# State mixer's front: VectorE copies six gate tiles from PSUM to float32 buffers, ScalarE's silu reads them, head transposes move into the first projection

## The chip, the cores and the metric

The kernel runs on the eight cores of one Trainium2 chip. Each core has TensorE (matmuls out of SBUF into PSUM), ScalarE (activation functions), VectorE, GpSimd (here it issues the loads of the weights and does some products) and SyncE (it issues the other transfers). Every core runs the same program on 1280 tokens of its own, and no core waits for another. The metric is the device time of the slowest core in microseconds (us); the median of the runs shown of the kernel before is 2640.45 us.

## The reference, cut to what matters

Four layers; layers 0 and 2 have the state mixer, layers 1 and 3 a Fourier mixer, and each is followed by an MLP. The change lies in the state mixer alone:

```python
def ssd_mixer(h, n_seg, h0_f, h0_b, w_in, conv_w, conv_b, dt_bias, a_log, d_skip, norm_w, w_out):
    b, L, _ = h.shape
    proj = h @ w_in
    z = proj[..., :D_INNER]                       # 2048 gate channels
    xbc = proj[..., D_INNER:D_INNER + D_XBC]      # 3072 channels: x, B, C
    dt_raw = proj[..., D_INNER + D_XBC:].reshape(b, L, 2, N_HEADS)
    xbc = jax.nn.silu(centred_dwconv(xbc, conv_w, conv_b, n_seg))
    ...
    dt = jax.nn.softplus((dt_raw + dt_bias).astype(jnp.float32))
    y_f, hf = ssd_scan(xs, dt[:, :, 0], A[0], Bm, Cm, h0_f)   # chunks of 128 tokens
    ...
    y = y.reshape(b, L, D_INNER) * jax.nn.silu(z)
    return rmsnorm(y, norm_w) @ w_out, hf, hb
```

Inside the scan, `dA = dt * A` is summed along each chunk (`cs`) and over it (`tot`), and tables of exponentials of both are made per head.

## The kernel before, in words

Activations lie with channels on the 128 partitions and 1280 tokens along the row. Each engine has a program of its own, written in the order in which it runs (`pe_program`, `act_program`, `dve_program`, `pool_program`, `sp_program`); they meet at counted semaphores. `S["zz"]` says that TensorE has finished a gate tile, `S["sz"]` that ScalarE has made its silu. An engine that waits holds all that stands behind it in its program.

PSUM holds two large buffers, `PA[0]` and `PA[1]` (1536 float32 columns each), and two small ones, `PM[0]` and `PM[1]` (512 columns). A tile of 128 output channels takes 24 matmuls (eight steps of 128 input channels, each over 512, 512 and 256 tokens), all in one `PA`, and tiles alternate between the two. So a tile can begin only when the tile two before it has been read out of its `PA`.

The front of the state mixer is this, in TensorE's order:

- `first_two` makes gate tiles 0 and 1 and the dt products (into `PM`), as the normed input arrives.
- Gate tile 2, `z(2)`. Then the first chunk sums: four matmuls with triangular constants into `PM`, which need the dt chain (`dAh`, `dAl`) of ScalarE and VectorE.
- `z(3)`. Then the second chunk sums (with ones), once ScalarE has copied the first out of `PM`.
- `z(4)`, then `z(5, heads_between)`: between the steps of tile 5 stand six groups of transposes of the head tables (`heads`), which VectorE copies out of `PM` (L1444).
- 24 projections `project(t)` of x, B and C. ScalarE opens the convolution of each (L1107), VectorE adds its two outer taps (L1253), ScalarE closes it. In layer 0 the first sixteen have 16 matmuls of the adaLN maps ahead of them. Projections 0 and 1 take over the `PA` of gate tiles 4 and 5, projection 2 that of projection 0.
- Gate tiles 6 to 15 come behind the projections.

ScalarE's order in the front: exp, ln and the copy of the dt chain, silu 0 and 1 (L1062, out of PSUM into `ygT`), two copies of the first chunk sums, an exp of them (`e_offk`), silu 2, the exps and logs of the tables, four small copies, silu 3, 4 and 5. VectorE's order: the dt adds out of `PM`, `dA`, `dAl`, two copies of the second chunk sums (L1422), the table products, the head tables (`cshl`, `nuhl`), the head copies, the edge weights, then the convolutions.

Weights come through five slots: GpSimd issues the load of tile n as soon as TensorE has released tile n - 5.

Of the kernel before, what the change touches and what calls it, by code (L numbers as in the profile page):

```python
# [7 lines left out]
F32 = mybir.dt.float32  # L8
BF16 = mybir.dt.bfloat16
AF = mybir.ActivationFunctionType  # L10
ALU = mybir.AluOpType

T = 1280
# [28 lines left out]
    "m1", "rt", "h1T", "m2h", "m2", "x",  # L42
    "cdft", "Ya", "Yv", "ldft", "fTa", "fTv", "fo", "fta",
    "dt_mm", "dtv", "dta", "cum", "cuma", "cumv", "tabv", "taba", "hl_tr", "hlT",
    "zz", "sz", "pj", "tma", "cva", "cvv", "cvs", "tr", "tm", "cbm", "cbt",
    "seg", "lt", "mt", "ydone", "Y", "dg", "hz", "hbf", "ob", "yo", "xw", "kc", "hb", "ho",
    "yg", "sqg", "sqg_mm", "gln", "gst", "gbc", "gcp", "st_x",
    "yn", "wo", "to", "outf",
# [3 lines left out]
def emit(before, now):  # L52
# [25 lines left out]
    with contextlib.ExitStack() as st:  # L78
# [3 lines left out]
        def tick(name, *event, by=1):  # L82
            total[name] = total.get(name, 0) + by
            now[(name,) + event] = total[name]
            return by

        def at(name, *event):
            return before.get((name,) + event, 1)
# [15 lines left out]
        def alloc(name, elems, dt, pat=None, **kw):  # L104
            o = off[0]
            off[0] = o + (elems * (4 if dt == F32 else 2) + 63) // 64 * 64
            assert off[0] <= ARENA, (name, off[0])
            return place(name, o, elems, dt, pat, **kw)
# [17 lines left out]
        ones_b = cb[:, CB_ONES:CB_ONES + 128]  # L126
# [38 lines left out]
        shin = alloc("shin", 128, F32)  # L165
        R1 = off[0]

        xTt = [alloc("xTt%d" % q, T, BF16) for q in range(3)]
        BgT = [alloc("BgT%d" % q, T, BF16) for q in range(2)]
        cvb = [rstd, alloc("cv1", T, F32)]  # L170
# [296 lines left out]
        def pe_program(pe):  # L467
            tile = [0]

            def mm(out, lhsT, rhs, start, stop):  # L470
                return pe.matmul(out, lhsT, rhs, start=start, stop=stop, skip_group_check=True)  # L471
# [185 lines left out]
            def ssd(i):  # L657
# [25 lines left out]
                def z(zt, between=None):  # L683
                    if zt % 2 == 0:
                        zw[0], zw[1] = weights(8, 256)
                    if 2 <= zt < 6 or zt >= 8:
                        pe.wait_ge(S["sz"], at("sz", j, zt - 2))
                    elif zt >= 6:
                        pe.wait_ge(S["cvv"], at("cvv", j, 22 + zt - 6, "n"))
                    linear(zt % 2, zw[1], (zt % 2) * 128, 8, 0, hT, True, True,  # L690
                           between=between).then_inc(S["zz"], tick("zz", j, zt))
                    if zt % 2 == 1:
                        release(zw[0], "zz", j, zt)


                z(2)
                for d in range(2):
                    outv = PM[d][:, 0:320].rearrange("p (c h) -> p c h", c=10)
                    pe.wait_ge(S["dtv"], at("dtv", j, "dAl"))
                    mm(outv, tri[d], dAh[:, :, d * 32:(d + 1) * 32], True, False)  # L700
                    mm(outv, tri[d], dAl[:, :, d * 32:(d + 1) * 32], False, True).then_inc(S["cum"], tick("cum", j, d, 0))
                z(3)
                for d in range(2):
                    outv = PM[d][:, 0:320].rearrange("p (c h) -> p c h", c=10)
                    pe.wait_ge(S["cuma"], at("cuma", j, d))
                    mm(outv, ones_b, dAh[:, :, d * 32:(d + 1) * 32], True, False)
                    mm(outv, ones_b, dAl[:, :, d * 32:(d + 1) * 32], False, True).then_inc(S["cum"], tick("cum", j, d, 1))
                def heads(u):

                    w, (c0, n4) = u // 3, QUADS[u % 3]  # L710
# [11 lines left out]
                    if ki >= 2:  # L722
                        heads(ki - 2)

                z(4)
                z(5, heads_between)

                def project(t, wide, col0):
                    if t < 2:
                        pe.wait_ge(S["sz"], at("sz", j, 4 + t))  # L730
                    else:
                        pe.wait_ge(S["cvv"], at("cvv", j, t - 2, "n"))

                    if i == 0 and t < 16:
                        ada(0, 8 + t, t % 2)

                    def between(ki):
                        if t >= 3:
                            to_tm_between(t - 3, ki)

                    if wide:
                        loaded_w[:] = weights(8, wide)
                    linear(t % 2, loaded_w[1], col0, 8, 0, hT, True, True, between=between).then_inc(S["pj"], tick("pj", j, t))
# [205 lines left out]
        def act_program(act):  # L949
# [91 lines left out]
            def ssd(i):  # L1041
# [13 lines left out]
                normed(q, mods[i % 2], 0, (5, 10), (7, 13) if i else (4, 12))  # L1055

                def sz(zt):
                    act.wait_ge(S["zz"], at("zz", j, zt))
                    if zt >= 14:

                        act.wait_ge(S["hl_tr"], at("hl_tr", j, 5))
                    act.activation(out=ygT[:, zt, :], in_=PA[zt % 2][:, 0:T], func=AF.Silu).then_inc(S["sz"], tick("sz", j, zt))  # L1062

                if j:
                    act.wait_ge(S["st_x"], at("st_x", j))
# [8 lines left out]
                copy(dAh, dA).then_inc(S["dta"], tick("dta", j, "dAh"))  # L1074
                sz(0)
                sz(1)
                for d in range(2):
                    act.wait_ge(S["cum"], at("cum", j, d, 0))
                    outv = PM[d][:, 0:320].rearrange("p (c h) -> p c h", c=10)
                    copy(cs[:, d], outv).then_inc(S["cuma"], tick("cuma", j, d))  # L1080
                act.wait_ge(S["cuma"], at("cuma", j, 1))
                act.activation(out=e_offk, in_=cs, func=AF.Exp).then_inc(S["taba"], tick("taba", j, "eoff"))

                sz(2)
                act.wait_ge(S["cumv"], at("cumv", j, 1))
                act.activation(out=kcd, in_=tot, func=AF.Exp).then_inc(S["taba"], tick("taba", j, "kcd"))
                act.wait_ge(S["tabv"], at("tabv", j, "t1"))
# [13 lines left out]
                def conv_open(t):  # L1101
                    g, r = t // 6, t % 6
                    ct = (g * 4 + r, 16 + g, 20 + g)[0 if r < 4 else r - 3]
                    act.wait_ge(S["pj"], at("pj", j, t))
                    if t >= 2:
                        act.wait_ge(S["cvs"], at("cvs", j, t - 2))
                    act.activation(out=cvb[t % 2], in_=PA[t % 2][:, 0:T], func=AF.Identity, bias=convb[:, ct:ct + 1],  # L1107
                                   scale=convw[:, ct, 1:2]).then_inc(S["cva"], tick("cva", j, t))
# [142 lines left out]
        def dve_program(dve):  # L1251
# [3 lines left out]
            def tt(out, in0, in1, op):  # L1255
                return dve.tensor_tensor(out=out, in0=in0, in1=in1, op=op)  # L1256
# [42 lines left out]
            def normed(q, i, half, a_off, tail, cuts):  # L1299

                mb = mods[i % 2]
                if q:
                    tail(0)
                for p in range(24):
                    for r in range(1, 3):
                        if q and p == cuts[r - 1]:
                            tail(r)
                    k, (cols, u, width) = p % 8, part_of(p // 8)
                    if p == 0:
                        dve.wait_ge(S["mods"], at("mods", i, half))  # L1310
                    if k == 0:
                        dve.wait_ge(S["rstd"], at("rstd", q, p // 8))
                    if p >= 4:
                        dve.wait_ge(S["hT"], at("hT", q, p - 4))
                    stt(tmod[p % 4][:, 0:width], x[:, k, cols], mb[:, a_off + k, u:u + 1], rstd[:, cols],
                        ALU.mult, ALU.mult).then_inc(S["tf"], tick("tf", q, p))
# [8 lines left out]
            def mlp_tail(i):  # L1325

                def tail(r):
                    dve.wait_ge(S["m2"], at("m2", i, 7, r))
                    residual_last(nmlp(i) + 1, r, PA[1], mods[i % 2], 40)

                return tail
# [59 lines left out]
            def ssd(i):  # L1391
# [8 lines left out]
                kfb = rows[:, RW_KF:RW_KF + 20].rearrange("p (d c) -> p d c", d=2).unsqueeze(3).to_broadcast([128, 2, 10, 32])  # L1400
                ncut = rows[:, RW_CUT:RW_CUT + 19]
                normed(q, i, 0, 48, mlp_tail(i - 1), (5, 10))
                if j:
                    dve.wait_ge(S["st_x"], at("st_x", j))
                dve.wait_ge(S["dt_mm"], at("dt_mm", j))
# [10 lines left out]
                dve.wait_ge(S["dtv"], at("dtv", j, "dA"))  # L1416
                tt(dAl, dA, dAh, ALU.subtract).then_inc(S["dtv"], tick("dtv", j, "dAl"))
                dve.memset(shin, 1.0 / 32.0)
                for d in range(2):
                    dve.wait_ge(S["cum"], at("cum", j, d, 1))  # L1420
                    outv = PM[d][:, 0:320].rearrange("p (c h) -> p c h", c=10)
                    dve.tensor_copy(out=tot[:, d], in_=outv).then_inc(S["cumv"], tick("cumv", j, d))  # L1422
# [6 lines left out]
                tt(kcd, kcd, kfb, ALU.mult).then_inc(S["tabv"], tick("tabv", j, "kcd"))  # L1429
                dve.wait_ge(S["taba"], at("taba", j, "t1"))  # L1430
                tt(wst, t1, dt_dch, ALU.mult).then_inc(S["tabv"], tick("tabv", j, "wst"))
                dve.wait_ge(S["taba"], at("taba", j, "ldt"))
                tt(negu, t1, cs, ALU.subtract).then_inc(S["tabv"], tick("tabv", j, "negu"))
                dve.wait_ge(S["tabv"], at("tabv", j, "negu"))
# [6 lines left out]
                for u in range(6):  # L1441
                    dst, (c0, n4) = (cshlT, nuhlT)[u // 3], QUADS[u % 3]
                    dve.wait_ge(S["hl_tr"], at("hl_tr", j, u))
                    dve.tensor_copy(out=dst[:, c0 * 128:(c0 + n4) * 128],  # L1444
                                    in_=PM[u % 2][:, 0:n4 * 128]).then_inc(S["hlT"], tick("hlT", j, u))

                def edge(ap):

# [310 lines left out]
```

## Time and profile before

| what | value |
|---|---|
| median of 3 runs | 2640.45 us |
| profiled execution | 2639.3 us |
| its slowest core, from the first to the last instruction | 2637.8 us |
| the eight cores | 2621.7 to 2637.8 us |
| TensorE busy (matmuls) | 2420.1 us, 92% |
| VectorE busy | 1138.6 us, 43% |
| ScalarE busy | 1027.8 us, 39% |
| GpSimd busy | 381.0 us, 14% |
| mean granted clock of TensorE, slowest core | 0.974 |

The span is that of the slowest core, core 1, whose trace all rows below come from; the 1.5 us between it and the execution's time lie around the program. The busy shares are means over stages of different kinds, so what a front of 37 us does is read from that front. Times in the rows count from the start of the span.

### The profile page before, as it was taken

The page shows a single profiled execution, that of the slowest core. Times are in us where ns is not written, and L with a number is a line of the kernel's source. Part 1 is how long each engine was busy: PE and PEld are TensorE (multiplying, and loading weights), DVE is VectorE, ACT ScalarE, POOL GpSimd, SP SyncE. Part 2 cuts the span into 40 slices and gives each one's busy share as a digit, 9 for nine tenths or more (in the row PEclk, how much of TensorE's full clock was granted, in tenths as well). Part 3 has the DMA queues.
Part 4 walks back from the last instruction along what each step waited for, and adds up shares of the span by engine and source line. Part 5 has one row for each costly group of instructions (what it writes and reads, how often), then busy time and mean ns, then how long its engine had stood idle before and what let it go on. Part 6 is the DMA issues. An engine that isn't in the chain of part 4 may idle for free.

```text
span 2637.8 us, 45155 instructions; the slowest of 8 cores (2621.7 to 2637.8 us)
## 1 busy us (share of the span) xinstructions
PE 2420.1 (92%) x17114; PEld 1317.4 (50%) x17114; DVE 1138.6 (43%) x1515; ACT 1027.8 (39%) x1399; POOL 381.0 (14%) x470
## 2 busy tenths in 40 slices
PE   2799899999999889999988988999999997989998
PEld 1455455544555434455545545555455552445554
DVE  0466388745321323432136727775633114163213
ACT  2566477624220323421045746774322004152201
POOL 1010355200111000011000025540011100000000
PEclk9899899999999999999999999999999998999999
DMA  9284322134666401466632223211266642023333
GB/s 191 47 144 75 73 81 74 58 64 81 113 119 113 82 39 27 86 113 128 138 76 49 49 49 94 97 66 49 49 121 119 120 75 86 1 49 65 57 64 96
DMA packets 69039, 215.89 MB, mean 82 GB/s; under 512 B 7776, under 2 KB 10208, under 8 KB 68832
## 3 DMA queue, kind: packets, MB, share of 16 engines
q0 software_dynamic: 42912, 151.28, 33.2%
q1 hardware_dynamic: 25920, 61.74, 6.8%
q8 instruction: 144, 2.36, 0.4%
q14 instruction: 63, 0.52, 0.1%
HBM read 332.78 MB, written 31.46 MB: 138 GB/s over the span
## 4 chain that ended last, share of the span: by engine, by line
PE 82%; ACT 5%; DVE 5%; issue 4%; DMA 3%; DVEq 0%; ACTq 0%; SPq 0%; POOL 0%; POOLq 0%
PE pa L471 77%; PE pm L471 5%; DMA arena<-xT 2%; DVE arena L1256 2%; DVE arena L1253 2%; ACT arena L989 1%; ACT arena L1204 1%; DVE arena L1381 1%; DMA arena<-ssd_w_zx 1%; ACT arena L951 1%; ACT arena L1107 0%; ACT arena L1189 0%; ACT arena L970 0%; DVE pm L1256 0%; ACT arena L1062 0%
## 5 line engine op out<-in xcount | busy, mean ns | idle before, releaser
L471 PE MATMUL pa<-arena 128*128 128x512 bf16 (+4 forms) x14802 | 2301.1, 315 | 126.2 <-ACT arena L1054 27.1
L471 PEld LDWEIGHTS pa<-arena 128*128 128x128 bf16 (+1 forms) x14802 | 1211.3, 100 | 1132.1 <-issue 294.2
L1256 DVE TENSOR_TENSOR arena<-arena 128x1024 bf16<-128x1024 bf16 (+5 forms) x448 | 401.5, 908 | 444.3 <-ACT arena L1003 368.5
L1253 DVE SCALAR_TENSOR_TENSOR arena<-pa,arena 128x1279 f32<-128x1279 f32 (+3 forms) x164 | 203.5, 1255 | 469.9 <-PE pa L471 435.4
L1003 ACT ACTIVATE arena<-pa 128x1280 f32<-128x1280 f32 x128 | 157.9, 1237 | 392.1 <-PE pa L471 392.1
L471 PE MATMUL pm<-arena 128*128 128x2 bf16 (+3 forms) x2312 | 223.8, 216 | 82.3 <-DVE pm L1256 22.0
L958 ACT ACTIVATE arena<-arena 128x1280 bf16<-128x1280 f32 x56 | 71.0, 1268 | 565.9 <-DVE arena L1253 476.2
L398 POOL TENSOR_TENSOR arena<-arena 128x512 bf16<-128x512 bf16 x160 | 207.7, 1301 | 308.9 <-PE pm L471 286.3
L951 ACT ACTIVATE arena<-pm 128x512 bf16<-128x512 f32 (+3 forms) x354 | 203.1, 592 | 97.3 <-PE pm L471 95.4
L1189 ACT ACTIVATE arena<-pa 128x512 bf16<-128x512 f32 x320 | 189.6, 599 | 124.1 <-PE pa L471 119.2
L1256 DVE TENSOR_TENSOR arena<-pa,arena 128x512 bf16<-128x512 f32 (+4 forms) x308 | 185.3, 613 | 112.8 <-PE pa L471 77.8
L1253 DVE SCALAR_TENSOR_TENSOR arena<-arena 128x512 f32<-128x512 f32 (+4 forms) x294 | 186.2, 689 | 82.7 <-ACT arena L1023 33.0
L471 PEld LDWEIGHTS pm<-arena 128*128 128x128 bf16 x2312 | 123.9, 98 | 178.9 <-issue 138.7
L378 POOL DMA_DIRECT2D arena<-ada_w x96 | 50.9, 531 | 794.7 <-PE pm L471 577.7
L378 POOL DMA_DIRECT2D arena<-mlp_w x128 | 68.0, 532 | 569.2 <-PE pa L471 517.8
L1256 DVE TENSOR_TENSOR pm<-pm,arena 128x512 f32<-128x512 f32 x128 | 88.9, 695 | 94.2 <-ACT arena L951 93.4
L989 ACT ACTIVATE arena<-arena 128x512 bf16<-128x512 f32 (+1 forms) x192 | 109.2, 639 | 6.3 <-DVE arena L1253 5.8
L1107 ACT ACTIVATE arena<-pa,arena 128x1280 f32<-128x1280 f32 x48 | 68.0, 1418 | 63.7 <-PE pa L471 63.7
L1062 ACT ACTIVATE arena<-pa 128x1280 bf16<-128x1280 f32 x32 | 39.2, 1237 | 66.6 <-PE pa L471 66.5
L1120 ACT ACTIVATE arena<-arena 128x1280 bf16<-128x1280 f32 x48 | 60.4, 1259 | 5.3 <-DVE arena L1256 5.3
L1384 DVE CAST arena<-pa 128x1280 bf16<-128x1280 f32 x8 | 11.9, 1492 | 113.9 <-PE pa L471 113.9
L378 POOL DMA_DIRECT2D arena<-ssd_w_zx x32 | 17.0, 531 | 238.3 <-PE pa L471 189.8
(42 smaller groups left out, 304.4 us busy)
## 6 DMA issues: line engine op xcount, KB each, us to landing
arena<-mlp_w POOLq DMA_DIRECT2D x128, 512.0 KB, 7.1
arena<-ada_w POOLq DMA_DIRECT2D x96, 512.0 KB, 5.2
st_out<-arena SPq DMA_DIRECT2D x80, 256.0 KB, 2.1
arena<-ssd_w_zx POOLq DMA_DIRECT2D x32, 512.0 KB, 5.9
arena<-xT SPq DMA_DIRECT2D x16, 640.0 KB, 12.4
arena<-ssd_w_out POOLq DMA_DIRECT2D x16, 512.0 KB, 9.3
arena<-dftA SPq DMA_DIRECT2D x16, 512.0 KB, 7.3
x_spill<-arena SPq DMA_DIRECT2D x8, 640.0 KB, 8.2
```

Of the source, the lines that this page charges most:

```text
L378: pool.dma_start(out=slots[:, n % NSLOT, 0:src.shape[1]], in_=src).then_inc(S[w], tick(w, by=16))
L398: pool.tensor_tensor(out=h8(xwt[d][n % 2]), in0=h8(x_tm[g][:, c, :]), in1=perhead(wst, d, c, g), op=ALU.mult).then_inc(S["xw"], tick("xw", ...
L471: return pe.matmul(out, lhsT, rhs, start=start, stop=stop, skip_group_check=True)
L951: return act.activation(out=out, in_=in_, func=AF.Copy)
L958: act.activation(out=sqb[k % 2], in_=x[:, k, :], func=AF.Square).then_inc(S["sq"], tick("sq", q, k))
L989: act.activation(out=hT[:, k, cols], in_=tmod[p % 4][:, 0:width], func=AF.Identity, bias=mb[:, b_off + k, u:u + 1]).then_inc(S["hT"], tick ...
L1003: act.activation(out=rt[ft % 2], in_=PA[ft % 2][:, 0:T], func=AF.Relu).then_inc(S["rt"], tick("rt", i, ft))
L1107: act.activation(out=cvb[t % 2], in_=PA[t % 2][:, 0:T], func=AF.Identity, bias=convb[:, ct:ct + 1], scale=convw[:, ct, 1:2]).then_inc(S["c ...
L1120: act.activation(out=out, in_=cvb[t % 2], func=AF.Silu).then_inc(S["cvs"], tick("cvs", j, t))
L1189: act.activation(out=LT[v % 2][:, d * 512:(d + 1) * 512], in_=SEG[d], func=AF.Exp).then_inc(S["lt"], tick("lt", j, u))
L1253: return dve.scalar_tensor_tensor(out=out, in0=in0, scalar=scalar, in1=in1, op0=op0, op1=op1)
L1256: return dve.tensor_tensor(out=out, in0=in0, in1=in1, op=op)
```

## The change

VectorE gets a new step, `keep_z`: it copies a finished gate tile (0 to 5) out of `PA` into one of three float32 buffers in SBUF, `zraw`, and ticks a new semaphore `S["zc"]`. A fourth copy waits for the silu of the first, and so on. TensorE's gate tiles 2 to 5 and projections 0 and 1 wait for the copy instead of the silu. ScalarE's silu 0 to 5 read `zraw`. The buffers lie where the convolution's buffers lie later.

The order of the programs changes too. On TensorE the first chunk sums stand behind `z(3)`, the second inside `z(4)` after its fifth step, and the six groups of head transposes go from tile 5 into projection 0. On ScalarE silu 2 goes ahead of the copies of the chunk sums. The convolution of projection 1 waits for silu 5. The transfers and their queues are not touched.

```diff
+        zraw = [place("zraw%d" % q, R1 + q * T * 4, T, F32) for q in range(3)]
...
-                    if 2 <= zt < 6 or zt >= 8:
+                    if 2 <= zt < 6:
+                        pe.wait_ge(S["zc"], at("zc", j, zt - 2))
+                    elif zt >= 8:
                         pe.wait_ge(S["sz"], at("sz", j, zt - 2))
...
+                def chunk_sums(part, lhsT):
+                    for d in range(2):
+                        outv = PM[d][:, 0:320].rearrange("p (c h) -> p c h", c=10)
+                        if part:
+                            pe.wait_ge(S["cuma"], at("cuma", j, d))
+                        else:
+                            pe.wait_ge(S["dtv"], at("dtv", j, "dAl"))
+                        mm(outv, lhsT[d], dAh[:, :, d * 32:(d + 1) * 32], True, False)
+                        mm(outv, lhsT[d], dAl[:, :, d * 32:(d + 1) * 32], False, True).then_inc(
+                            S["cum"], tick("cum", j, d, part))
+
                 z(2)
-                for d in range(2):
...
                 z(3)
-                for d in range(2):
...
+                chunk_sums(0, tri)
+                z(4, lambda ki: chunk_sums(1, (ones_b, ones_b)) if ki == 4 else None)
+                z(5)
...
-                z(4)
-                z(5, heads_between)
-
                 def project(t, wide, col0):
                     if t < 2:
-                        pe.wait_ge(S["sz"], at("sz", j, 4 + t))
+                        pe.wait_ge(S["zc"], at("zc", j, 4 + t))
...
                     def between(ki):
+                        if t == 0:
+                            heads_between(ki)
...
                 def sz(zt):
-                    act.wait_ge(S["zz"], at("zz", j, zt))
+                    if zt < 6:
+                        act.wait_ge(S["zc"], at("zc", j, zt))
+                    else:
+                        act.wait_ge(S["zz"], at("zz", j, zt))
...
-                    act.activation(out=ygT[:, zt, :], in_=PA[zt % 2][:, 0:T], func=AF.Silu).then_inc(S["sz"], tick("sz", j, zt))
+                    act.activation(out=ygT[:, zt, :], in_=zraw[zt % 3] if zt < 6 else PA[zt % 2][:, 0:T],
+                                   func=AF.Silu).then_inc(S["sz"], tick("sz", j, zt))
...
                 sz(0)
                 sz(1)
+                sz(2)
                 for d in range(2):
                     act.wait_ge(S["cum"], at("cum", j, d, 0))
...
-                sz(2)
                 act.wait_ge(S["cumv"], at("cumv", j, 1))
...
+                    if t == 1:
+                        act.wait_ge(S["sz"], at("sz", j, 5))
...
+                def keep_z(zt):
+                    dve.wait_ge(S["zz"], at("zz", j, zt))
+                    if zt >= 3:
+                        dve.wait_ge(S["sz"], at("sz", j, zt - 3))
+                    dve.tensor_copy(out=zraw[zt % 3], in_=PA[zt % 2][:, 0:T]).then_inc(S["zc"], tick("zc", j, zt))
+
+                keep_z(0)
+                keep_z(1)
...
                 dve.memset(shin, 1.0 / 32.0)
+                keep_z(2)
+                keep_z(3)
...
                 tt(wst, t1, dt_dch, ALU.mult).then_inc(S["tabv"], tick("tabv", j, "wst"))
+                keep_z(4)
                 dve.wait_ge(S["taba"], at("taba", j, "ldt"))
...
+                    if u == 1:
+                        keep_z(5)
```

In order, on VectorE in the first mixer's front, from the last normed rows to the head tables. `pa0` and `pa1` are the large PSUM buffers, `pm0` and `pm1` the small ones, `arena` is SBUF. Before:

```order
L1253 SCALAR_TENSOR_TENSOR arena<-arena 128x256 [waits s_hT] x7
L1256 TENSOR_TENSOR arena<-pm0,arena 128x512 [waits s_dt_mm,s_ld_rows]
L1256 TENSOR_TENSOR arena<-pm1,arena 128x128
L1253 SCALAR_TENSOR_TENSOR arena<-arena 128x640 [waits s_dta]
L1256 TENSOR_TENSOR arena<-arena 128x640 [waits s_dta,s_dtv]
L1418 MEMSET arena 128x128
L1422 COPY arena<-pm0 128x320 [waits s_cum]
L1422 COPY arena<-pm1 128x320 [waits s_cum]
```

The same place after:

```order
L1266 SCALAR_TENSOR_TENSOR arena<-arena 128x256 [waits s_hT] x7
L1420 COPY arena<-pa0 128x1280 [waits s_zz]
L1420 COPY arena<-pa1 128x1280 [waits s_zz]
L1269 TENSOR_TENSOR arena<-pm0,arena 128x512 [waits s_dt_mm,s_ld_rows]
L1269 TENSOR_TENSOR arena<-pm1,arena 128x128
L1266 SCALAR_TENSOR_TENSOR arena<-arena 128x640 [waits s_dta]
L1269 TENSOR_TENSOR arena<-arena 128x640 [waits s_dta,s_dtv]
L1439 MEMSET arena 128x128
L1420 COPY arena<-pa0 128x1280 [waits s_zz]
L1420 COPY arena<-pa1 128x1280 [waits s_zz,s_sz]
L1445 COPY arena<-pm0 128x320 [waits s_cum]
L1445 COPY arena<-pm1 128x320 [waits s_cum]
```

Two copies now stand ahead of the dt adds, and two between the dt chain and the copies of the chunk sums; the fourth waits for a silu as well as for its tile.

On TensorE in the same front, around the first chunk sums. Before they follow gate tile 2, which ends in the first row, and gate tile 3 follows them:

```order
L471 MATMUL pa0<-arena 128x256
L471 MATMUL pm0<-arena 128x320 [waits s_dtv]
L471 MATMUL pm0<-arena 128x320
L471 MATMUL pm1<-arena 128x320 [waits s_dtv]
L471 MATMUL pm1<-arena 128x320
L471 MATMUL pa1<-arena 128x512 [waits s_sz]
```

After, they follow gate tile 3, and gate tile 4 follows them:

```order
L472 MATMUL pa1<-arena 128x256
L472 MATMUL pm0<-arena 128x320 [waits s_dtv]
L472 MATMUL pm0<-arena 128x320
L472 MATMUL pm1<-arena 128x320 [waits s_dtv]
L472 MATMUL pm1<-arena 128x320
L472 MATMUL pa0<-arena 128x512 [waits s_w1,s_zc]
```

The sums moved back by a tile, and the tile behind them waits for VectorE's copy (`s_zc`; `s_w1` is the weights' arrival) where the other waited for ScalarE's silu (`s_sz`).

On ScalarE in the same front, from the copies of the first chunk sums to the first convolution. Before:

```order
L951 ACTIVATE arena<-pm1 128x320 [waits s_cum]
L1082 ACTIVATE arena<-arena 128x640 [waits s_cuma]
L1062 ACTIVATE arena<-pa0 128x1280 [waits s_zz]
L1086 ACTIVATE arena<-arena 128x640 [waits s_cumv]
L1088 ACTIVATE arena<-arena 128x640 [waits s_tabv]
L1090 ACTIVATE arena<-arena 128x640 [waits s_tabv]
```

After:

```order
L958 ACTIVATE arena<-pm1 128x320 [waits s_cum]
L1094 ACTIVATE arena<-arena 128x640 [waits s_cuma]
L1097 ACTIVATE arena<-arena 128x640 [waits s_cumv]
L1099 ACTIVATE arena<-arena 128x640 [waits s_tabv]
L1101 ACTIVATE arena<-arena 128x640 [waits s_tabv]
```

Silu 2 left its place between the exponentials of the tables.

## Rows read from the trace of the kernel before

**Rows 1.** Waits, whole kernel: engine, line waited for: us in total, times, longest.

```profile
PE pa L471 <- ACT arena L1062: 25.3, 6, 7.3
```

**Rows 2.** Waits of TensorE from 80 to 270 us.

```profile
PE pa L471 <- ACT arena L1062: 12.7, 3, 7.3
PE pa L471 <- DMA arena<-ssd_w_zx: 3.4, 2, 2.2
```

**Rows 3.** Stretches: us, busy us of PE, PEld, DVE, ACT, POOL (instructions), clock, DMA share, GB/s.

```profile
81.00:118.20 37.20, 24.49 (x125) 12.75 (x125) 12.10 (x21) 19.88 (x24) 1.58 (x3) 0.82 0.24 43
118.20:205.00 86.80, 82.83 (x768) 50.83 (x766) 59.57 (x104) 53.16 (x56) 13.24 (x25) 1.00 0.81 138
...
1368.00:1405.00 37.00, 24.36 (x124) 12.69 (x124) 12.05 (x21) 19.89 (x24) 1.58 (x3) 0.82 0.17 29
```

**Rows 4.** Timeline, TensorE, first mixer: start us, us, instructions [idle before <- releaser].

```profile
80.38 0.63 PE L471 MATMUL pm<-arena 128*128 128x64 bf16 x16
...
88.34 6.26 PE L471 MATMUL pa<-arena 128*128 128x512 bf16 x24 [7.33 <-ACT arena L1062]
...
94.43 0.71 PE L471 MATMUL pm<-arena 128*128 128x320 bf16 x4
...
94.98 4.49 PE L471 MATMUL pa<-arena 128*128 128x512 bf16 x24
...
99.30 0.71 PE L471 MATMUL pm<-arena 128*128 128x320 bf16 x4
...
109.88 3.36 PE L471 MATMUL pa<-arena 128*128 128x512 bf16 x9 [4.86 <-ACT arena L1062]
...
116.82 0.70 PE L471 MATMUL pa<-arena 128*128 128x512 bf16 x3
...
117.59 0.70 PE L471 MATMUL pa<-arena 128*128 128x512 bf16 x3
...
118.24 9.62 PE L471 MATMUL pa<-arena 128*128 128x2 bf16 x80
...
128.28 6.91 PE L471 MATMUL pa<-arena 128*128 128x2 bf16 x65 [0.42 <-DVE arena L1253]
...
151.64 1.78 PE L471 MATMUL pa<-arena 128*128 128x512 bf16 x9 [2.15 <-DMA arena<-ssd_w_zx]
```

**Rows 5.** Timeline, VectorE and ScalarE, first mixer's front.

```profile
81.19 0.89 DVE L1256 TENSOR_TENSOR arena<-pm,arena 128x512 f32<-128x512 f32 x2 [2.54 <-PE pm L471]
...
85.66 1.28 ACT L1062 ACT_TABLE_LOAD   x1
85.81 0.82 DVE L1256 TENSOR_TENSOR arena<-arena 128x640 bf16<-128x640 f32 x1 [1.00 <-ACT arena L951]
...
86.95 2.37 ACT L1062 ACTIVATE arena<-pa 128x1280 bf16<-128x1280 f32 x2
...
94.97 0.77 ACT L951 ACTIVATE arena<-pm 128x320 f32<-128x320 f32 x2 [5.65 <-PE pm L471]
...
99.84 0.89 DVE L1422 COPY arena<-pm 128x320 f32<-128x320 f32 x2 [13.06 <-PE pm L471]
...
102.94 1.56 DVE L1256 TENSOR_TENSOR arena<-arena 128x640 f32<-128x640 f32 x2 [0.48 <-ACT arena L1086]
```

**Rows 6.** Timeline, TensorE, second mixer's front.

```profile
1375.29 6.20 PE L471 MATMUL pa<-arena 128*128 128x512 bf16 x24 [7.26 <-ACT arena L1062]
...
1414.66 6.11 PE L471 MATMUL pa<-arena 128*128 128x512 bf16 x33 [0.75 <-DVE arena L1253]
```

**Rows 7.** Four lines' own views: duration ns min/median/max, first and last start us, forms.

```profile
L1384 DVE CAST arena<-pa x8: 1491/1492/1492, 971.5 to 2295.4; 128x1280 bf16<-128x1280 f32 x8
...
L1422 DVE COPY arena<-pm x4: 480/486/492, 99.8 to 1387.1; 128x320 f32<-128x320 f32 x4
...
L1062 ACT ACTIVATE arena<-pa x32: 1231/1237/1239, 87.0 to 1578.4; 128x1280 bf16<-128x1280 f32 x32
...
L1120 ACT ACTIVATE arena<-arena x48: 1257/1259/1270, 129.3 to 1530.0; 128x1280 bf16<-128x1280 f32 x48
```

More of the change, by code:

```diff
@@ L44 @@
     "dt_mm", "dtv", "dta", "cum", "cuma", "cumv", "tabv", "taba", "hl_tr", "hlT",
-    "zz", "sz", "pj", "tma", "cva", "cvv", "cvs", "tr", "tm", "cbm", "cbt",
+    "zz", "zc", "sz", "pj", "tma", "cva", "cvv", "cvs", "tr", "tm", "cbm", "cbt",
     "seg", "lt", "mt", "ydone", "Y", "dg", "hz", "hbf", "ob", "yo", "xw", "kc", "hb", "ho",
@@ L693, in z @@
                         release(zw[0], "zz", j, zt)
-                z(2)
-                for d in range(2):
[L698 to L701, printed above, removed]
-                z(3)
-                for d in range(2):
[L704 to L707, printed above, removed]
+                def chunk_sums(part, lhsT):
[8 more added lines that the diff above has]
+                            S["cum"], tick("cum", j, d, part))
+                z(2)
+                z(3)
+                chunk_sums(0, tri)
+                z(4, lambda ki: chunk_sums(1, (ones_b, ones_b)) if ki == 4 else None)
+                z(5)
                 def heads(u):
```

## The prediction

> **What bounds the kernel now.** I read the waits first, over the whole kernel. One entry there belongs to the edited code alone: TensorE stood still 25.3 us, in six stops, behind L1062, ScalarE's silu of a gate tile [rows 1]. Next come the waits of the first mixer: 12.7 us in three stops, the longest 7.3 us, beside 3.4 us behind the weights [rows 2]. Then the stretches: from 81.0 to 118.2 us TensorE is busy 24.5 of 37.2 us at a mean granted clock of 0.82, while ScalarE is busy 19.9 us and VectorE 12.1 us; the second mixer gives the same picture from 1368 to 1405 us [rows 3]. In the stretch behind it TensorE is busy 82.8 of 86.8 us at clock 1.00. So in these two fronts no engine is full. A chain over three engines sets the end there, and at each link TensorE waits.
>
> The timeline shows the links [rows 4, 5]. Gate tiles 0 and 1 and the dt matmuls end at 81.01 us (80.38 plus 0.63). Tile 2 wants the PSUM buffer of tile 0, so it wants silu 0. On ScalarE that stands behind the dt tables and a table load (85.66 us), and starts at 86.95 us; tile 2 starts at 88.34 us, 7.33 us late. After that stop the clock is at its lower level (1.2 GHz) at first: tile 2's 24 matmuls take 6.26 us, where tile 3 goes from 94.98 to 99.30 us, 4.32 us, at the upper level (2.4 GHz). The second large stop, 4.86 us ahead of tile 5 at 109.88 us, waits for silu 3 behind the second half of the tables, and the clock falls again. The first projection starts at 118.24 us, the third at 128.28 us.
>
> **What the change removes.** TensorE waits for VectorE's copies instead, six per mixer. The matmuls stay the same, so the new front is the matmuls at full pace plus what waits are left. Pace, from the rows: a tile 4.32 us; a group of chunk sums 0.55 us (94.43 to 94.98); the 16 adaLN matmuls in a layer-0 projection 0.49 us (80 matmuls in 9.62 us, less two tiles, halved); four head transposes 0.23 us (a step of three matmuls with them takes 0.77 us, 116.82 to 117.59, without them 0.54, an eighth of 4.32), so 1.15 us for all twenty [rows 4].
>
> **What a copy costs.** The trace has no 128x1280 copy to float32. Its nearest rows on VectorE: the cast of the same shape out of PSUM takes 1.49 us, the float32 copy of 320 columns 0.486 us, which scaled by columns gives 1.94 us [rows 7]. I take 1.5 us, since a fixed part that is in the small copy is paid once; the end of 1.94 us is kept for the range. Below, ScalarE's own read of such a tile takes 1.24 us [rows 7]. Twelve copies are 18 us of VectorE in stretches where it is idle two thirds of the time, so only their place in its queue can matter.
>
> ScalarE's silu now reads SBUF. The nearest rows are its silu out of PSUM, 1.237 us, and out of SBUF at the same shape, 1.259 us [rows 7]: 0.02 us more, twelve times, off the path. The Trainium skill's page "VectorE: DVE Perf Modes" (section Specifications) speaks against this division: VectorE sits closer to SBUF, ScalarE closer to PSUM, and the change has each read the other's memory. The trace agrees in sign; by the rule alone one would expect a loss, and by the rows it comes to 0.26 us in all, which the sum leaves out.
>
> **The new waits, one by one (first mixer).** Behind each copy stands the rest of VectorE's queue, so I follow both.
> - Tile 0 ends about 79.6 us (tile 1's part and the dt matmuls lie behind it), copy 0 at 81.2: tile 2 starts 0.3 us after the dt matmuls. Copy 1 follows to 82.7, ahead of the dt adds, which stood at 81.19 us [rows 5]; the dt chain is 1.6 us late. It took 5.44 us to the low half of dA (81.19 to 86.63), so it is done at 88.2 us. The chunk sums that want it now come after tile 3, at 90.0: covered by 1.8 us.
> - Copy 2 runs 88.4 to 89.9, copy 3 from 90.2 to 91.7 (it needs silu 0, done about 89.8). Tile 4 wants copy 2 at 90.6, tile 5 wants copy 3 at 95.4: covered.
> - The second chunk sums sit inside tile 4, after its fifth step, at 93.3 us. They want ScalarE's copies of the first sums, now behind three silus: load 1.28 us from 87.3, three silus of 1.185 us (two took 2.37), two copies 0.77 [rows 5], so 92.9. Covered by 0.4 us.
> - The tables then run from VectorE's copies of the sums at 94.0 us. Before, the third table product ended 4.66 us after that point (99.84 to 104.50) with a table load of 1.28 us in between, which falls away since no silu comes there any more; so 97.4 to 98.1, copy 4 to 99.7. The first projection wants it at 99.8 us: covered by 0.1 us. The first head transpose wants the first head table, about 101.4, at 102.0: covered by 0.5 us.
> - Copy 5 is put between the second and third of the head copies. The fifth group of transposes waits for the third copy, and TensorE stops 0.9 us.
> - The first convolution on VectorE begins behind the last head copy and the edge weights, about as late as its input; the third projection waits 0.9 us for it, where it waited 0.42 us [rows 4].
>
> Sum from the end of the dt matmuls to the third projection: 0.3 + 4 x 4.32 + 2 x 0.55 + first projection (0.49 + 4.32 + 1.15 + 0.9) + second (0.49 + 4.32) + 0.9 = 31.25 us, against 47.27 before (81.01 to 128.28): **16.0 us** saved. The second mixer has no adaLN matmuls, and with 0.5 us more wait at the convolution it needs 30.8 us against 46.63 (1368.03, which is 1375.29 less its wait of 7.26, to 1414.66 [rows 6]): **15.8 us**. Together 31.8 us. All cores run the same program and none waits for another, so the slowest core gets it too.
>
> If the copy is 1.94 us, copies 0, 4 and 5 each stand 0.4 us later on the path and the covers of 0.1 to 0.5 us are gone: some 2 us a mixer, 28 us saved. If the waits left over (0.9 and 0.9) are not there, it is 35 us.
>
> **Rivals.**
> - *The weights of layer 0 take the gain back.* In its projections the DMA engines are busy 0.81 of the time [rows 3], and TensorE already waited 3.4 us for weights [rows 2]. If the stream, not TensorE, sets the end there, only the second mixer gains: 2639.3 - 15.8 = 2623.5. For it: that share. Against it: each fetch is released by a matmul group that now comes 16 us earlier too, and during the front the share is 0.24, so there is no backlog to carry over.
> - *The wait moves into the tables.* The covers at the chunk sums, at copy 4 and at the head transposes are 0.1 to 0.5 us, and a link more late than I have it opens one stop of a few us in each mixer. With 2 us for the stop and 1.9 us for the clock after it (6.26 less 4.32) it is 4 us each: 2615.
> - *Slower than before: TensorE at its lower clock throughout.* If the short stops at each copy keep the clock at 1.2 GHz from tile 2 through the second projection, six tiles take 8.64 us in place of 4.32: 25.9 us lost against 16 gained in each mixer, 2639.3 + 20 = 2659. It decides where stops are long enough to lower the clock: the stop of 4.86 us did, while after the one of 2.15 us at 151.64 us nine matmuls took 1.78 us, full pace [rows 4]. My stops are all below 1 us, so this is unlikely.
> - *The change doesn't do what it says.* VectorE's third copy waits for tile 2, which waits for the first copy, and its fourth for silu 0. If that ring holds TensorE as the silu did, the time stays at 2639. The pairs above have covers of 0.5 us and more at these places, so little speaks for it.
>
> **How the numbers follow.** The profiled execution took 2639.3 us, so 2607.5; it lay 1.15 us under the median of the runs shown, so 2608.6 against that. I say 2608. Chances: the forecast 0.65 with its own range of 2604 to 2613 (35 to 28 us, and the distance to the median); weights of layer 0 0.15; tables 0.13; slower clock 0.02; no effect 0.03; more than 35 us 0.02. The range from 2603 to 2624 takes in the forecast and the first two rivals, and the rest is left out. No case reaches 2% (52.8 us): TensorE's whole loss in the two fronts is 2 x (47.27 less 29.15 of matmuls), 36 us. So within 2%, which is about what a measurement of this kernel can tell from no change, holds 0.97; slower by over 2% 0.02 (the slower clock case lies at 0.7% and would have to reach further); faster by over 2% 0.01.
>
> **What the changed profile would show.** TensorE's waits behind the gate silu gone, and in their place stops below 1 us behind VectorE's copies; tile 2 starting within half a us of the dt matmuls; granted clock near 1.00 in the front; the first projection some 18 us after the dt matmuls instead of 37; copies of about 1.5 us; a stop near 0.9 us inside the first projection; two silu table loads fewer in all; DMA waits in layer 0's projections still near 3 us. I would be wrong if those DMA waits grew by ten us or more, or a stop of over 2 us stood at the chunk sums or the head transposes.

## The result, and the profile after

The changed kernel takes 2607.6 us (median of three executions, 2607.3 to 2609.2 us) against 2639.5 and 2640.5 us before: a ratio of 0.988, with a 95% interval of 0.987 to 0.990. Executions in which the cores of one die ran at a visibly lower clock are left out of every time and every comparison here. The profiled execution took 2609.16 us; its slowest core is core 6, with a span of 2607.6 us, and the rows of after come from that core.

The waits of TensorE from 75 to 270 us, which answer to [rows 2] (columns as there):

```profile
PE pa L472 <- DMA arena<-ssd_w_zx: 3.9, 2, 2.2
...
PE pa L472 <- DMA arena<-ssd_w_bc: 1.5, 2, 0.9
PE pa L472 <- DVE arena L1266: 1.4, 3, 0.6
...
PE pm L472 <- DVE arena L1468: 0.7, 1, 0.7
PE pa L472 <- DVE arena L1420: 0.6, 1, 0.6
```

The 12.7 us behind the silu of the gate tiles are gone from the list. In their place stand 0.6 us behind the first copy (L1420) and 0.7 us behind a head copy (L1468).

The first front, from the end of the dt matmuls to the third projection, as a stretch (us, busy us of PE, PEld, DVE, ACT, POOL, then clock, DMA share, GB/s):

```profile
81.74:112.74 31.00, 28.88 (x201) 16.59 (x206) 24.18 (x36) 20.50 (x25) 2.68 (x6) 1.00 0.51 94
```

The same stretch of the kernel before, 81.01 to 128.28 us, for comparison:

```profile
81.01:128.28 47.27, 34.14 (x206) 18.21 (x206) 17.35 (x30) 22.86 (x27) 2.64 (x5) 0.86 0.32 60
```

It is 31.00 us long instead of 47.27, with TensorE at clock 1.00 throughout, and its matmuls are busy some 5 us less for nearly the same count (201 records and 206): that part of the gain is the clock. VectorE is busy 24.2 us in 31, where it had been idle most of the time.

The timeline of TensorE in the first front, after, which answers to [rows 4]:

```profile
81.11 0.63 PE L472 MATMUL pm<-arena 128*128 128x64 bf16 x16
...
82.36 8.60 PE L472 MATMUL pa<-arena 128*128 128x512 bf16 x47 [0.62 <-DVE arena L1420]
...
90.80 0.71 PE L472 MATMUL pm<-arena 128*128 128x320 bf16 x4
...
94.05 0.71 PE L472 MATMUL pm<-arena 128*128 128x320 bf16 x4
...
106.39 0.38 PE L472 MATMUL pm<-arena 128*128 128x128 bf16 x4 [0.70 <-DVE arena L1468]
...
112.74 6.91 PE L472 MATMUL pa<-arena 128*128 128x2 bf16 x64 [0.59 <-DVE arena L1266]
```

Tiles 2 and 3 run as one piece of 8.60 us where tile 2 alone had taken 6.26 us after its stop. The three stops that are left, 0.62, 0.70 and 0.59 us, are all short.

VectorE and ScalarE in the same stretch, which answers to [rows 5]:

```profile
80.51 2.89 DVE L1420 COPY arena<-pa 128x1280 f32<-128x1280 f32 x2 [1.13 <-PE pa L472]
...
83.32 0.88 DVE L1269 TENSOR_TENSOR arena<-pm,arena 128x512 f32<-128x512 f32 x2
...
88.82 1.43 DVE L1420 COPY arena<-pa 128x1280 f32<-128x1280 f32 x1
89.08 3.59 ACT L1072 ACTIVATE arena<-arena 128x1280 bf16<-128x1280 f32 x3
...
91.14 1.49 DVE L1420 COPY arena<-pa 128x1280 f32<-128x1280 f32 x1 [0.89 <-PE pa L472]
...
92.57 0.74 ACT L958 ACTIVATE arena<-pm 128x320 f32<-128x320 f32 x2
...
98.60 1.48 DVE L1420 COPY arena<-pa 128x1280 f32<-128x1280 f32 x1
...
104.43 1.48 DVE L1420 COPY arena<-pa 128x1280 f32<-128x1280 f32 x1
```

All six copies are there, in the places that the new order gives them. Their price, and the silu's from SBUF, in the two lines' own views (columns as in [rows 7]):

```profile
L1420 DVE COPY arena<-pa x12: 1427/1482/1492, 80.5 to 1377.2; 128x1280 f32<-128x1280 f32 x12
```

```profile
L1072 ACT ACTIVATE arena<-pa x20: 1237/1237/1238, 241.1 to 1547.9; 128x1280 bf16<-128x1280 f32 x20
L1072 ACT ACTIVATE arena<-arena x12: 1252/1263/1272, 89.1 to 1378.8; 128x1280 bf16<-128x1280 f32 x12
L1072 ACT ACT_TABLE_LOAD  x4: 1283/1283/1283, 87.8 to 1374.7; - x4
```

The second mixer, which answers to [rows 6]:

```profile
1354.10 0.63 PE L472 MATMUL pm<-arena 128*128 128x64 bf16 x16
...
1385.48 6.11 PE L472 MATMUL pa<-arena 128*128 128x512 bf16 x32 [0.93 <-DVE arena L1266]
```

From 1354.73 to 1385.48 us it is 30.75 us, against 46.63 before.

So on these two cores the fronts are 16.27 and 15.88 us shorter, 32.2 us together, and the executions that the ratio compares are 32 us apart. The spans of the two cores, 2637.8 and 2607.6 us, are only 30.2 us apart; the part on the prediction comes back to this.

### The profile page after: what moved, and what is told of

It reads as the page before. It is cut to its first block, busy times and chain, and to the rows that moved or that the text cites. A ratio compares the mean times of both kernels' runs of the same rounds, so it can differ in the third digit from the quotient of the medians.

```text
span 2607.6 us, 44881 instructions; the slowest of 8 cores (2595.4 to 2607.6 us)
## 1 busy us (share of the span) xinstructions
PE 2381.9 (91%) x16812; PEld 1315.4 (50%) x17114; DVE 1155.1 (44%) x1527; ACT 1022.5 (39%) x1395; POOL 380.1 (15%) x470
## 4 chain that ended last, share of the span: by engine, by line
PE 80%; DVE 6%; ACT 5%; issue 5%; DMA 3%; DVEq 0%; ACTq 0%; SPq 0%; POOL 0%; POOLq 0%
PE pa L472 76%; PE pm L472 4%; DMA arena<-xT 2%; DVE arena L1269 2%; DVE arena L1266 2%; ACT arena L996 1%; ACT arena L1217 1%; DVE arena L1394 1%; DMA arena<-ssd_w_zx 1%; ACT arena L958 1%; ACT arena L1202 1%; DVE pm L1269 0%; ACT arena L977 0%; ACT arena L1120 0%; ACT arena L972 0%
## 5 line engine op out<-in xcount | busy, mean ns | idle before, releaser
L472 PE MATMUL pa<-arena 128*128 128x512 bf16 (+4 forms) x14570 | 2263.6, 314 | 134.3 <-ACT arena L1061 27.4
L472 PE MATMUL pm<-arena 128*128 128x2 bf16 (+3 forms) x2242 | 197.1, 211 | 82.2 <-ACT arena L1254 21.3
L958 ACT ACTIVATE arena<-pa 128x1280 bf16<-128x1280 f32 x8 | 9.9, 1237 | 102.8 <-PE pa L472 102.8
## 6 DMA issues: line engine op xcount, KB each, us to landing
arena<-xT SPq DMA_DIRECT2D x16, 640.0 KB, 12.5
```

The costliest lines, as they stand in the source:

```text
L958: return act.activation(out=out, in_=in_, func=AF.Copy)
```

## The experiments

The theory was that two things are needed: the copies free PSUM early, and the new order keeps the tables of the scan out of TensorE's way. Its rivals were that one of the two alone is the gain; that the lower clock after a stop is no part of it; and that VectorE is idle enough for copies to cost nothing. Times below are medians of a run's executions, beside the kernel before on the same chip (2640.1 us for the first four, 2638.15 us for the last three). The edits are shown against the changed kernel, that of the idle work against the kernel before.

**Copies without the order.** Chunk sums behind tiles 2 and 3, head transposes in tile 5, silu 2 between the tables, as before the change; the last copy behind the six head copies, since it could not come earlier.

```diff
                 z(2)
+                chunk_sums(0, tri)
                 z(3)
-                chunk_sums(0, tri)
-                z(4, lambda ki: chunk_sums(1, (ones_b, ones_b)) if ki == 4 else None)
-                z(5)
+                chunk_sums(1, (ones_b, ones_b))
...
+                z(4)
+                z(5, heads_between)
```

> VectorE's copies and the gate waits on them stay, but the chunk sums stand behind gate tiles 2 and 3, the head transposes in tile 5 and silu 2 between the tables, as before the change. Theory (both halves are needed: the copies free PSUM, the order keeps TensorE off the tables): TensorE starts tile 2 within 1 us of the dt matmuls, but stops some 2.5 us at the first chunk sums and some 4 us inside tile 5 at the first head transpose, with a fall of the clock there; about 8 us gained in each mixer instead of 16, so near 2624 us against 2640 before. Rival (the copies alone are the gain): 2608 us, as with the whole change.

Measured: 2619.1 us, ratio 0.992 (0.990 to 0.994), so 21 of the 32 us. TensorE's timeline in the first front:

```profile
82.23 4.49 PE L472 MATMUL pa<-arena 128*128 128x512 bf16 x24 [0.40 <-DVE arena L1420]
88.99 0.78 PE L472 MATMUL pm<-arena 128*128 128x320 bf16 x4 [2.27 <-DVE arena L1269]
89.57 6.13 PE L472 MATMUL pa<-arena 128*128 128x512 bf16 x24
...
105.28 0.38 PE L472 MATMUL pm<-arena 128*128 128x128 bf16 x4 [3.08 <-DVE arena L1269]
```

Both expected stops are there, 2.27 us at the first chunk sums and 3.08 us at the first head transpose, both behind table work on VectorE. The stop at the transposes is a us shorter than the 4 us expected, and the loss against the change is some 11 us in place of 16. The copies alone are not the whole gain.

**The order without copies.** Silu 0 to 5 read PSUM again and TensorE waits for them; no `keep_z`.

```diff
-                    if 2 <= zt < 6:
-                        pe.wait_ge(S["zc"], at("zc", j, zt - 2))
-                    elif zt >= 8:
+                    if 2 <= zt < 6 or zt >= 8:
                         pe.wait_ge(S["sz"], at("sz", j, zt - 2))
```

> The order of the change on TensorE and ScalarE stays, but there are no copies: silu 0 to 5 read PSUM and TensorE waits for them. Theory: tile 2 still stops 7.3 us for silu 0, and tile 5 stops about 7 us for silu 3, now without the head transposes on its far side; nothing is gained, 2640 us within 5. Rival (the order is the gain): 2608 us or a good part of the way, 2620.

Measured: 2641.66 us, ratio 1.001 (1.000 to 1.002): no gain. The stops in the first front, behind the silu (L1067 here):

```profile
88.05 10.24 PE L472 MATMUL pa<-arena 128*128 128x512 bf16 x48 [7.33 <-ACT arena L1067]
...
111.38 8.21 PE L472 MATMUL pa<-arena 128*128 128x512 bf16 x49 [7.68 <-ACT arena L1067]
```

The first stop is as long as in the kernel before, and the second grew from 4.86 to 7.68 us, as the order took work from in front of it. The order alone is worth nothing; with the copies it is worth the last 11 us (2619 to 2608).

**The head transposes back in tile 5.** Everything else as in the change; the last copy behind the head copies.

```diff
-                z(5)
-
...
+                z(5, heads_between)
+
                 def project(t, wide, col0):
...
-                        if t == 0:
-                            heads_between(ki)
```

> The whole change, but the six groups of head transposes stand in gate tile 5 again (and the last copy behind the six head copies). Theory: the first group wants the head tables some 4 us before they are there, TensorE stops about 4 us inside tile 5 and the clock falls for a while; 4 to 6 us lost per mixer against the change, 2616 to 2620 us. Rival (that move is of no account): 2608 us.

Measured: 2618.49 and 2618.69 us, 11 us above the change; two executions are too few for an interval. The stop, and the clock around it in two stretches (columns as above):

```profile
101.09 0.58 PE L472 MATMUL pm<-arena 128*128 128x128 bf16 x4 [4.03 <-DVE arena L1267]
```

```profile
97.06:101.09 4.03, 0.01 (x1) 0.03 (x1) 3.86 (x6) 2.55 (x6) 0.00 (x0) 0.78 0.00 0
101.09:106.50 5.41, 5.41 (x26) 3.13 (x27) 2.95 (x6) 3.45 (x3) 0.00 (x0) 0.53 0.00 0
```

The stop is 4.03 us, and the 5.4 us behind it run at a granted clock of 0.53. During the stop VectorE is busy 3.86 of 4.03 us: it is making the tables that the transposes want. So of the order, the move of the transposes carries nearly all.

**Idle work in the stops of the kernel before.** The waits stay; TensorE fills the two large stops of each front with matmuls into a small PSUM buffer that nobody reads.

```diff
+                def fill(sem, event, count):
+                    pe.wait_ge(S[sem], at(sem, j, event))
+                    for _ in range(count):
+                        mm(PM[0][:, 0:512], ident, hT[:, 0, 0:512], True, True)
+
+                fill("dtv", "raw", 26)
                 z(2)
...
                 z(4)
+                fill("cumv", 1, 21)
                 z(5, heads_between)
```

> The kernel before, with idle work for TensorE in its two large stops of each front: 26 matmuls of 512 columns into a small PSUM buffer ahead of gate tile 2, and 21 ahead of tile 5, whose results nobody reads. The waits stay. Theory (a stop costs its own length and then the lower clock): tile 2 takes 4.3 to 4.5 us instead of 6.26, tile 5 starts at full pace, 3 to 4 us gained in each mixer, near 2633 us; about a quarter of the change's gain was the clock. Rival (the clock after a stop is no part of it): 2640 us.

Measured: 2628.7 us, ratio 0.996 (0.994 to 0.997). The kernel is faster with 94 matmuls more. Its first front from the dt matmuls to the third projection:

```profile
80.36:122.95 42.59, 39.34 (x246) 21.05 (x252) 17.30 (x30) 22.86 (x27) 2.64 (x5) 1.00 0.36 68
```

The clock is 1.00 and the front takes 42.59 us instead of 47.27. So 4.7 of the 16.3 us that the change gains in a front are the clock after the stops, more than the 3 to 4 us expected. The rest is in the main the stops themselves: [rows 4] show 12.6 us of them in this front (7.33, 4.86 and 0.42), the change has 1.9 us. Over two fronts the clock makes 9.4 us; the measured gain, 11.4 us, has it within its interval.

**The change once more**, as the measure for the next two.

> The changed kernel once more, on the chip of the two runs below, as their measure: 2608 us within 4, 0.988 of the kernel before.

Measured: 2607.85 us, ratio 0.989 (0.987 to 0.991), so 30.3 us less than the kernel before on this chip.

**Every copy twice.**

```diff
+                    dve.tensor_copy(out=zraw[zt % 3], in_=PA[zt % 2][:, 0:T]).then_inc(S["zd"], tick("zd", j, zt))
+                    dve.wait_ge(S["zd"], at("zd", j, zt))
                     dve.tensor_copy(out=zraw[zt % 3], in_=PA[zt % 2][:, 0:T]).then_inc(S["zc"], tick("zc", j, zt))
```

> The whole change with every copy of a gate tile made twice, the second behind the first (1.5 us and a semaphore more, six times a mixer). Theory (the copies have little cover: copy 0, 2, 4 and 5 are within half a us of the path): tile 2 starts 1.5 us later, tile 4 and the first projection stop some 2 and 1.4 us for their copies, the stop among the head transposes grows by 1.5 us, some 6 us lost per mixer, near 2620 us. Rival (VectorE is idle enough to hide them): 2608 to 2611 us.

Measured: 2621.01 us in one execution, the profiled one; so the time has no interval, and the trace carries the point:

```profile
83.61 10.28 PE L472 MATMUL pa<-arena 128*128 128x512 bf16 x47 [2.21 <-DVE arena L1422]
...
95.04 2.65 PE L472 MATMUL pa<-arena 128*128 128x512 bf16 x14 [0.61 <-DVE arena L1422]
...
105.41 2.18 PE L472 MATMUL pa<-arena 128*128 128x2 bf16 x25 [1.23 <-DVE arena L1422]
...
112.85 0.38 PE L472 MATMUL pm<-arena 128*128 128x128 bf16 x4 [2.29 <-DVE arena L1470]
```

The stops stand where the theory puts them, at copies 0, 2 and 4 and among the transposes, 6.3 us in this front against 1.3 us at the same places in the change. The stop at copy 2, ahead of tile 4, was expected at some 2 us and is 0.61 us, since tiles 2 and 3 ahead of it ran partly at the lower clock: they took 10.28 us in place of 8.60 us, and so reached tile 4 1.7 us later. In the second mixer, where these two tiles ran at full pace after the same stop, it is 2.29 us:

```profile
1361.73 8.60 PE L472 MATMUL pa<-arena 128*128 128x512 bf16 x47 [2.21 <-DVE arena L1422]
...
1373.16 4.33 PE L472 MATMUL pa<-arena 128*128 128x512 bf16 x14 [2.29 <-DVE arena L1422]
```

Twelve copies that VectorE had idle time for cost some 13 us. It is their place in the queue that counts.

**Two moves more.** Edge weights ahead of the copies of the second chunk sums; the last two groups of transposes in the second projection.

```diff
                 keep_z(3)
+                for a, tap in ((0, 0), (1, 2)):
+                    ins = tt(edge_w[:, :, a, :], ...
...
-                def heads_between(ki):
-                    if ki >= 2:
+                def heads_between(t, ki):
+                    if t == 0 and 2 <= ki < 6:
                         heads(ki - 2)
+                    elif t == 1 and ki < 2:
+                        heads(4 + ki)
```

> The change with two moves: the edge weights of the convolution are made on VectorE ahead of the copies of the second chunk sums, where it idles 2 us, and the last two groups of head transposes go from the first into the second projection. Theory: the stop of 0.7 us at the transposes goes and the stop of 0.6 to 0.9 us at the third projection is halved, about 1 us per mixer, 2606 us, by the trace alone since that is below what the times resolve. Rival (both stops come back elsewhere, as the copies stand in the same queue): 2608 us and the front as long as before, 31.0 us from the dt matmuls to the third projection.

Measured: 2605.95 us, ratio 0.988 (0.987 to 0.990); its four executions lie from 2603.9 to 2607.3 us, those of the change beside it from 2607.1 to 2609.2 us. The first front on its slowest core:

```profile
81.93 0.63 PE L472 MATMUL pm<-arena 128*128 128x64 bf16 x16
...
82.96 8.81 PE L472 MATMUL pa<-arena 128*128 128x512 bf16 x48 [0.40 <-DVE arena L1422]
...
113.02 5.12 PE L472 MATMUL pa<-arena 128*128 128x2 bf16 x50 [0.83 <-DVE arena L1268]
```

The stop among the transposes is gone, but the one at the third projection grew from 0.59 to 0.83 us in this front, and from 0.93 to 1.26 us in the second. The front is 30.46 us (82.56 to 113.02), half a us less than 31.00; the second is 30.00 us against 30.75. Both sides had a share: one stop went, and a part of it came back at the convolution behind the same queue. It is the fastest version here, by about 2 us, which is at the edge of what these times tell apart; the two fronts account for 1.3 us of it.

## Which steps of the prediction held, and which failed

- *The step of the sum that failed: everything behind the third projection was put at nothing.* The sum adds up the fronts and carries their gain whole to the end ("so the slowest core gets it too"), for the weights with a reason (they are fetched earlier too), for the rest with none. Averaged over the eight cores, the two fronts (from the dt matmuls to the third projection's convolution) are 31.3 us shorter, close to the 31.8 us forecast, but the spans only 27.9 us (2629.7 to 2601.8 us); in the second profile of the change, on another chip, the fronts give 31.3 us again and the spans 29.8 us. So 1.5 to 3.4 us of the gain were gone at the end, and like compared with like the slowest core gained less than forecast: 30.1 us between the two profiled executions (2639.3 to 2609.16 us) and 30.3 us on the second chip.
- *Where it went.* In the first profile 0.7 us is a front that begins that much later, ahead of any edited line; in the second the front begins 0.4 us earlier, so no effect of the change can be read from it. Layer 0's projections lose 0.9 us on the average core in the first profile and about 0.3 us in the second; the first mixer's late gate tiles and scan lose 0.8 and 1.6 us. What causes these losses stays open: no run tests them. On the slowest core of the first profile the weights show what a part of it is. Its lead over the slowest core of the kernel before falls by 2.8 us in layer 0's projections. One stop there, behind a weight load, is as long as the one of 2.15 us in [rows 4], but the matmuls behind it ran partly at the lower clock, where those in [rows 4] ran at full pace:

```profile
136.68 2.75 PE L472 MATMUL pa<-arena 128*128 128x512 bf16 x8 [2.22 <-DMA arena<-ssd_w_zx]
```

```profile
136.68:141.78 5.10, 5.10 (x25) 2.73 (x25) 2.52 (x5) 0.84 (x3) 0.00 (x0) 0.67 1.04 158
```

At a clock of 0.67 these 5.10 us are some 1.7 us longer than at 1.00 (an estimate, 5.10 x 0.33).
- *The total.* Forecast 2608 us, measured 2607.6 and 2607.85 us. The two fronts were to give 16.0 and 15.8 us; on the slowest cores they gave 16.27 and 15.88 us. That the compared executions lie 32 us apart, as forecast, is in part luck: on the slowest cores the fronts gained 0.4 us more than forecast, and what was lost behind them was not in the sum.
- *What bounds the front.* A chain over three engines, with a wait at each link: shown by the two halves, of which one alone gives 21 us and the other nothing.
- *The copy.* Taken at 1.5 us out of 1.24 to 1.94; it is 1.48 us. The row of the same shape was the right neighbour, and scaling the small copy by its columns was not.
- *Silu from SBUF.* Taken at 1.259 us from the nearest row; it is 1.263 us, 0.026 us above the silu from PSUM, 0.3 us in all. The Trainium skill's page "VectorE: DVE Perf Modes" (section Specifications) puts ScalarE closer to PSUM. The trace agrees with that in sign.
- *Four links were a little off.* Tile 2 waits 0.62 us for its copy (0.4 us on most other cores), where I had 0.3 and named half a us as the bound. The third projection of layer 0 waits 0.59 us for its convolution, where I had 0.9. The stop among the transposes, put at 0.9, is 0.70. The second mixer's third projection waits 0.93 us, where I had about 1.4, although I also wrote that my stops are all below 1 us. The errors nearly cancel in the sum: 31.25 us forecast, 31.00 us measured.
- *The rival of the weights.* It did not decide, but it took something. I said that the DMA waits would stay near 3 us; on the slowest core they are 5.4 us (3.9 and 1.5), and in the second profile 3.4 us. They fall on different cores in each execution: summed over the eight cores, such waits are 12.5 us before, 16.9 and 15.7 us after, about half a us more per core.
- *The rival of the slower clock* was argued from a step that failed. I took the stop of 2.15 us that left the clock alone as a sign that stops near two us are safe. The change's own stop of 2.22 us behind the weights did not leave it alone, nor did one of 2.21 us in the run with each copy twice, which was followed by 5 us at a granted clock of 0.67 (last section). The stops at the copies stayed below 1 us, so the fronts did not hang on it.
- *The rival of the tables* did not come about: the covers held, and the only stop there is the 0.70 us at the transposes. Its price of 4 us for a stop of 2 us (2 and 1.9 for the clock) fits what the runs show: 2.21 us, and some 1.7 us for the 5.10 us at 0.67 behind it.

## What to carry to other kernels

When a matmul engine waits for a slow reader of PSUM, look for what stands ahead of that reader in its own queue; a plain copy by an engine that is idle there can free the buffer at once, even at the price of more work in total. But the copy stands in a queue too: the gain came whole only when the work on TensorE that wants late tables was moved behind matmuls that want nothing. A stop can cost more than its length: behind the stops of 4.03, 4.86 and 7.33 us in these fronts the matmuls ran partly at the lower clock, and behind shorter ones of 2.2 us some did and some did not. So count with the clock when you price a stop, and end the sum where the program ends, not where the changed stretch does.

## What the runs showed of the hardware

Stops of nearly the same length were followed by different clocks. The kernel before has a stop of 2.15 us in layer 0's projections, behind weights; the stretch behind it ran at 1.00:

```profile
151.64:156.00 4.36, 4.36 (x30) 2.59 (x31) 2.59 (x5) 1.28 (x3) 0.00 (x0) 1.00 1.04 157
```

In the run with every copy twice, the stretches behind the stops of 2.21 and 2.29 us:

```profile
83.60:88.70 5.10, 5.09 (x19) 2.35 (x19) 3.33 (x4) 1.48 (x3) 0.00 (x0) 0.67 0.98 187
...
112.85:117.00 4.15, 4.15 (x34) 2.29 (x35) 3.94 (x7) 2.30 (x2) 0.00 (x0) 0.68 0.21 69
```

In the second mixer of the same run, the stretches behind the stops of 2.21 and 2.29 us at the same two places:

```profile
1361.73:1366.83 5.10, 5.10 (x29) 2.76 (x29) 3.32 (x4) 1.49 (x3) 0.00 (x0) 1.00 0.73 144
...
1392.32:1396.47 4.15, 4.10 (x27) 2.42 (x29) 3.94 (x6) 2.30 (x2) 0.00 (x0) 1.00 0.20 65
```

With the copies alone, the stretch behind the stop of 2.27 us:

```profile
88.99:95.50 6.51, 6.51 (x28) 3.20 (x29) 1.33 (x1) 6.39 (x8) 0.00 (x0) 0.74 0.03 6
```

Two more stand further up: the change's stop of 2.22 us behind the weights, with 0.67 behind it, and that of 2.29 us at tile 4 in the second mixer with every copy twice, where 14 matmuls took 4.33 us in place of 2.65 us. Of these eight stops between 2.1 and 2.3 us, five were followed by a stretch that ran partly at 1.2 GHz, and three were not. The same stop at the same place of one program came out either way, so its length alone does not decide it. What does, these runs do not show.
